# Prompt attention in units of one prompt and a pair of heads, its accumulators read in place, and a part of the rotation on GpSimd

## The edit

The attention of the prompts of both layers goes through one new function. A unit is now one prompt and a pair of heads: 256 columns for each of two heads, so that both heads lie side by side in one bank. Two banks (4 and 5) are used in turn. VectorE copies only the sums out of the accumulator; the product with the reciprocal reads the accumulator in PSUM, and a bank is free when that product is done. In layer 1, VectorE does only the sine product of the rotation of the latent queries; the cosine product and the sum run on GpSimd. The reciprocals of the last two units of layer 1 are issued on ScalarE after the first exponential of the latent attention.

```diff
-        def prompt_attention(units, bufs, fill, lag=2):
...
+        def joint_attention(units, pt, rt, fill, lag=2):
+            W, n, npt = SEQ, len(units), len(pt)
+            base_pv, base_fin, base_rl, base_cp = hp_pv.n, hp_fin.n, hp_rl.n, cp_sum.n
+            hs = []
+            for t, un in enumerate(units):
+                un["acc"] = hold(4 + t % 2, by=hp_fin, at=base_fin + t + 1, told=False)
+                hs.append(hold(2 * (t % 2), wide=True))
+            def ja_scores(t):
+                un, h = units[t], hs[t]
+                for s_, k in un["ready"]:
+                    T.wait_ge(s_, k)
+                room(h)
+                for kt in range(2):
+                    for half in range(2):
+                        ins = T.matmul(banks[h.b + half][:, W * kt:W * kt + W], un["k"](half, kt), un["q"](half), start=True, stop=True)
+                ins.then_inc(h.full, 1)
+            def ja_values(t):
+                un, h = units[t], hs[t]
+                acc = banks[un["acc"].b]
+                room(un["acc"])
+                for kt in range(2):
+                    for half in range(2):
+                        ins = T.matmul(acc[:, W * half:W * half + W], un["v"](kt, half), pt[t % npt][:, half, kt, :],
+                                       start=(kt == 0 and half == 0), stop=(kt == 1), skip_group_check=True)
+            def ja_tensor():
+                for t in range(n):
+                    ja_scores(t)
+                        ja_values(t - lag)
+                    ja_values(t)
+            def ja_fin(t, one):
+                r_ = rt[t % 2]
+                A.wait_ge(cp_sum.sem, base_cp + t + 1)
+                A.activation(r_, r_, AF.Ln).then_inc(own_act.sem, own_act.one())
+                A.activation(r_, r_, AF.Exp, scale=-1.0).then_inc(hp_rl.sem, one)
+            def ja_scalar():
+                for t in range(n):
+                    h = hs[t]
+                    A.wait_ge(h.full, h.at)
+                    if t >= npt:
+                        A.wait_ge(hp_pv.sem, base_pv + t - npt + 1)
+                    A.activation(pt[t % npt][:].rearrange("p i h w -> p i (h w)"), ps[:, h.b:h.b + 2, :], AF.Exp, scale=units[t]["scale"]
+                                 ).then_inc(h.empty, 1)
+                    fill[1](t)
+                    if t >= lag + 1:
+                        ja_fin(t - lag - 1, hp_rl.one())
+                ja_fin(n - lag - 1, hp_rl.one())
+            def ja_sums(t):
+                un, r_ = units[t], rt[t % 2]
+                acc = banks[un["acc"].b]
+                V.wait_ge(hp_pv.sem, base_pv + t + 1)
+                if t >= 2:
+                    V.wait_ge(hp_fin.sem, base_fin + t - 1)
+                if un["sink"] is None:
+                    V.tensor_copy(r_[0:64], acc[64:128, 0:W])
+                    V.tensor_copy(r_[64:128], acc[0:64, W:2 * W]).then_inc(cp_sum.sem, cp_sum.one())
+                    return
+                s0, s1 = un["sink"]
+                V.tensor_scalar_add(r_[0:64], acc[64:128, 0:W], esink[64:128, s0:s0 + 1])
+                V.tensor_scalar_add(r_[64:128], acc[0:64, W:2 * W], esink[0:64, s1:s1 + 1]).then_inc(cp_sum.sem, cp_sum.one())
+            def ja_scale(t):
+                un, r_ = units[t], rt[t % 2]
+                acc = banks[un["acc"].b]
+                V.wait_ge(hp_rl.sem, base_rl + t + 1)
+                V.tensor_tensor(un["out"][0:64], acc[0:64, 0:W], r_[0:64], ALU.mult)
+                V.tensor_tensor(un["out"][64:128], acc[64:128, W:2 * W], r_[64:128], ALU.mult).then_inc(hp_fin.sem, hp_fin.one())
+            def ja_vector():
+                for t in range(n + lag + 1):
+                        fill[2](t)
+                    if 0 <= t - lag < n:
+                        ja_sums(t - lag)
+                    if t >= lag + 1:
+                        ja_scale(t - lag - 1)
+            def ja_pool():
+                for t in range(n + 1):
+                    fill[3](t)
+            ja_tensor()
+            ja_scalar()
+            ones = [hp_rl.one() for t in range(n - lag, n)]
+            ja_vector()
+            ja_pool()
+            return lambda: [ja_fin(n - lag + i, one) for i, one in enumerate(ones)]
...
-        units = prompt_units(4, lambda m, half, a, b: Qap[64 * half:64 * half + 64, m, a:b],
-                             lambda m, half, a, b: Kap[64 * half:64 * half + 64, a:b],
-                             lambda m, t, half: Vap[:, t, 64 * half:64 * half + 128], SC_A, lambda m: OTp[:, m, :],
-                             lambda m: [(hq[m].empty, hq[m].done), (p_kb.sem, 1), (p_vb.sem, 2)])
-        units += prompt_units(4, lambda m, half, a, b: Qbp[0:96, 2 * m + half, a:b],
-                              lambda m, half, a, b: Kbp[0:96, 2 * m + half, a:b],
-                              lambda m, t, half: Vbp[:, t, m, 64 * half:64 * half + 128], SC_B, lambda m: OTp[:, 4 + m, :],
-                              lambda m: [(hn[m].empty, hn[m].done), (hpq[m // 2].empty, hpq[m // 2].done),
-                                         (hkb[m].empty, hkb[m].done), (hvb[3].empty, hvb[3].done), (p_kb.sem, 2)])
+        units = []
+        for m in range(4):
+            for s_ in range(2):
+                units.append(dict(scale=SC_A, sink=None, out=OTp[:, m, s_ * SEQ:s_ * SEQ + SEQ],
+                                  q=lambda half, m=m, a=s_ * SEQ: Qap[64 * half:64 * half + 64, m, a:a + SEQ],
+                                  k=lambda half, kt, a=s_ * SEQ: Kap[64 * half:64 * half + 64, a + kt * 128:a + kt * 128 + 128],
+                                  v=lambda kt, half, s_=s_: Vap[:, 2 * s_ + kt, 64 * half:64 * half + 128],
+                                  ready=[(hq[m].empty, hq[m].done), (p_kb.sem, 1), (p_vb.sem, 2)]))
+        for m in range(4):
+            for s_ in range(2):
+                units.append(dict(scale=SC_B, sink=None, out=OTp[:, 4 + m, s_ * SEQ:s_ * SEQ + SEQ],
+                                  q=lambda half, m=m, a=s_ * SEQ: Qbp[0:96, 2 * m + half, a:a + SEQ],
+                                  k=lambda half, kt, m=m, a=s_ * SEQ: Kbp[0:96, 2 * m + half, a + kt * 128:a + kt * 128 + 128],
+                                  v=lambda kt, half, m=m, s_=s_: Vbp[:, 2 * s_ + kt, m, 64 * half:64 * half + 128],
+                                  ready=[(hn[m].empty, hn[m].done), (hpq[m // 2].empty, hpq[m // 2].done),
+                                         (hkb[m].empty, hkb[m].done), (hvb[3].empty, hvb[3].done), (p_kb.sem, 2)]))
         V.wait_ge(n_out.sem, NP.out0 + 8)
-        pair_attention(units, True, npt=4, rt=tm[0:2])
+        pt0 = [mem.alloc("pt%d" % i, [2, 2, SEQ], BF16) for i in range(4)]
+        joint_attention(units, pt0, [tm[i][:, 0:SEQ] for i in range(2)], [lambda t: None] * 4)()
+        mem.free("pt0", "pt1", "pt2", "pt3")
         V.wait_ge(hp_fin.sem, hp_fin.n)
         hm = hold(5, by=mod_add, at=12, told=False)
         for k in range(8, 12):
@@ -1583,7 +1594,7 @@
         norm_apply(NW[0], 0, 0, 1, hfw[:, :, 0:384])
         V.wait_ge(mod_add.sem, 12)
         NF = Norm(lambda c: xTp[:, c, :], TP, bank=4, own=rsp)
-        out_p = project_out(woute, ld_woe, [dict(ready=(hp_fin.sem, 8), OT=lambda kc: OTp[:, kc, :], x=lambda m: xTp[:, m, :],
+        out_p = project_out(woute, ld_woe, [dict(ready=(hp_fin.sem, 16), OT=lambda kc: OTp[:, kc, :], x=lambda m: xTp[:, m, :],
...
-        def s1_turn(i, between=None):
+        def s1_turn(i):
             c0, o, n, out = tiles[i]
             t = turns[i]
             q, w1, w2 = temps()
@@ -2197,14 +2208,30 @@
             V.tensor_tensor(w2[:, 0:n], banks[t.hp.b][:, 0:n], tab1[:, 1, o:o + n], ALU.mult).then_inc(t.hp.empty, 1)
             V.tensor_tensor(w1[:, 0:n], qgf[t.r % 2][:, 0:n], tab1[:, 0, o:o + n], ALU.mult).then_inc(own_dve.sem, own_dve.one())
             V.wait_ge(own_dve.sem, own_dve.n)
-            if i < len(kcs):
-                V.tensor_tensor(out[0], w1[0:64, 0:n], w2[0:64, 0:n], ALU.add)
-                V.tensor_tensor(out[1], w1[64:128, 0:n], w2[64:128, 0:n], ALU.add).then_inc(rp_done.sem, rp_done.one())
-            else:
-                V.tensor_tensor(out, w1[:, 0:n], w2[:, 0:n], ALU.add).then_inc(rp_done.sem, rp_done.one())
+            V.tensor_tensor(out[0], w1[0:64, 0:n], w2[0:64, 0:n], ALU.add)
+            V.tensor_tensor(out[1], w1[64:128, 0:n], w2[64:128, 0:n], ALU.add).then_inc(rp_done.sem, rp_done.one())
             tt_last[q] = t2_last[0] = (rp_done.sem, rp_done.n)
-            if between is not None:
-                between()
+
+        def s1_sin(i):
+            c0, o, n, out = tiles[i]
+            t = turns[i]
+            V.wait_ge(t.hp.full, t.hp.at)
+            V.wait_ge(rp_done.sem, t.r - 1 if i >= 4 else turns[1].r + 1)
+            V.tensor_tensor(sn[i % 2][:, 0:n], banks[t.hp.b][:, 0:n], tab1[:, 1, o:o + n], ALU.mult).then_inc(t.hp.empty, 1)
+
+        def s1_rest(i):
+            c0, o, n, out = tiles[i]
+            t = turns[i]
+            w1 = t1[i % 2]
```

(61 more changed lines are left out.)

## The computation

```python
SEQ = 256; HEAD_DIM = 64; N_HEADS_A = 8; N_HEADS_B = 8; N_HEADS_C = 16

def softmax_attend(q, k, v, scale, bias=None, sink=None):
    s = jnp.einsum('bqhgd,bthd->bhgqt', q, k, preferred_element_type=jnp.float32) * scale
    if sink is not None:
        sk = jnp.broadcast_to(sink.astype(jnp.float32)[None, :, :, None, None], s.shape[:-1] + (1,))
        p = jax.nn.softmax(jnp.concatenate([s, sk], axis=-1), axis=-1)[..., :-1]
    else:
        p = jax.nn.softmax(s, axis=-1)
    return jnp.einsum('bhgqt,bthd->bqhgd', p.astype(v.dtype), v)

def apply_rope(x, cos, sin):          # latent queries and keys of layer 1
    x1 = x[..., 0::2].astype(jnp.float32)
    x2 = x[..., 1::2].astype(jnp.float32)
    out = jnp.stack([x1 * c - x2 * s, x1 * s + x2 * c], axis=-1).reshape(x.shape)
    return out.astype(x.dtype)
```

## Where the time went without the edit

| stretch of the profile (us from the start) | PE busy | DVE busy | ACT busy | granted clock |
|---|---|---|---|---|
| prompt attention of layer 0, 95.7 to 120.8 (25.1 us) | 15.59 | 22.73 | 18.59 | 0.84 |
| its end, modulation and squares, 120.8 to 127.2 (6.4 us) | 6.37 | 4.83 | 3.43 | 0.56 |
| prompt attention of layer 1, 895 to 934 (39 us) | 27.73 | 29.73 | 26.72 | 1.00 |
| turn to the latent attention, 934 to 944 (10 us) | 3.58 | 4.83 | 5.96 | 0.74 |
| whole span | 1156.1 (88%) | 717.9 (54%) | 759.7 (58%) | 0.958 |

### One profiled run, no edit

How to read it: one execution, slowest core, us unless ns; L and a number is a source line. 1 busy time by engine, 2 the same in 40 slices (tenths; PEclk the granted TensorE clock), 3 DMA queues, 4 the chain that set the end, 5 groups by cost and what they waited for, 6 DMA issues and landing times.

```text
span 1318.2 us, 26264 instructions; the slowest of 8 cores (1310.7 to 1318.2 us)
## 1 busy us (share of the span) xinstructions
PE 1156.1 (88%) x8290; PEld 737.7 (56%) x8348; DVE 717.9 (54%) x1302; ACT 759.7 (58%) x1232; POOL 144.4 (11%) x219
## 2 busy tenths in 40 slices
PE   2577787779999999999999999997679999898997
PEld 1234344347888888645555555456444555647886
DVE  0358466654355443486666611267666888437743
ACT  2466566558999999573443411367576776434431
POOL 2040203221000000000000001000001221101100
PEclk9987888789999999999999999999888999999999
DMA  9991402127543942355343063360203555808911
GB/s 177 177 202 38 125 21 100 52 43 150 97 75 72 161 93 54 68 95 96 65 65 62 4 124 64 67 113 1 45 1 50 96 97 97 148 1 168 157 30 65
DMA packets 33680, 112.63 MB, mean 85 GB/s; under 512 B 5264, under 2 KB 12336, under 8 KB 32400
## 3 DMA queue, kind: packets, MB, share of 16 engines
q0 software_dynamic: 22752, 86.30, 38.5%
q1 hardware_dynamic: 10384, 24.25, 6.1%
q10 hardware_dynamic: 416, 0.40, 0.1%
HBM read 188.43 MB, written 5.85 MB: 147 GB/s over the span
## 4 chain that ended last, share of the span: by engine, by line
PE 74%; DVE 8%; issue 7%; ACT 6%; DMA 3%; POOL 1%; DVEq 0%; ACTq 0%; another core or an unknown queue 0%; POOLq 0%
PE ps L1915 18%; PE ps L1992 12%; PE ps L1121 8%; PE ps L1109 8%; PE ps L2316 5%; PE ps L1392 3%; PE ps L1303 3%; DMA w<-w_mod 3%; PE ps L968 2%; PE ps L956 2%; PE ps L652 2%; DVE tm L481 1%; PE ps L447 1%; PE ps L1363 1%; PE ps L2092 1%
## 5 line engine op out<-in xcount | busy, mean ns | idle before, releaser
L1154 ACT ACTIVATE pt<-ps 128x1024 bf16<-128x1024 f32 x240 | 221.5, 1113 | 9.1 <-PE ps L1109 8.1
L1915 PE MATMUL ps<-h2s,wup 128*128 128x385 bf16 (+3 forms) x1408 | 197.5, 300 | 5.3 <-DMA wup<-w_up_r 2.1
L1915 PEld LDWEIGHTS ps<-h2s,wup 128*128 128x128 bf16 x1408 | 136.8, 97 | 65.1 <-issue 7.5
L1928 ACT ACTIVATE ct<-ps,consts 128x384 f32<-128x384 f32 (+2 forms) x110 | 71.2, 649 | 136.1 <-PE ps L1915 96.8
L1004 ACT ACTIVATE pt<-ps 128x518 bf16<-128x518 f32 (+5 forms) x160 | 86.6, 567 | 39.9 <-PE ps L968 37.7
L1953 DVE SCALAR_TENSOR_TENSOR ct<-ps,consts,ct 128x258 f32<-128x258 f32 (+3 forms) x110 | 64.9, 590 | 70.5 <-ACT ct L1928 70.4
L1992 PE MATMUL ps<-actT,wdn 128*128 128x384 bf16 (+1 forms) x521 | 99.1, 347 | 0.4
L2316 PE MATMUL ps<-h2p,wup 128*128 128x512 bf16 x337 | 88.3, 388 | 4.9 <-DVE ct L2338 2.4
L440 ACT ACTIVATE sqr<-xTs 128x384 bf16<-128x384 f32 (+2 forms) x64 | 30.0, 471 | 103.5 <-DVE xTs L1264 103.3
L1264 DVE SCALAR_TENSOR_TENSOR xTs<-ps,mod,xTs 128x384 f32<-128x384 f32 (+2 forms) x64 | 35.0, 551 | 97.0 <-PE ps L1992 76.4
L447 PE MATMUL ps<-sqr,onesb 128*128 128x384 bf16 (+4 forms) x135 | 43.5, 341 | 40.9 <-ACT sqr L440 32.1
(11 more groups left out here) (266 smaller groups left out, 2121.4 us busy)
## 6 DMA issues: line engine op xcount, KB each, us to landing
wup<-w_up_r POOLq DMA_DIRECT2D x66, 512.0 KB, 5.8
wa<-w_mod POOLq DMA_DIRECT2D x36, 512.0 KB, 8.9
wdn<-w_down_r POOLq DMA_DIRECT2D x8, 704.0 KB, 9.2
wdx<-w_down_r POOLq DMA_DIRECT2D x8, 704.0 KB, 14.1
wm<-w_mod POOLq DMA_DIRECT2D x8, 512.0 KB, 15.4
woute<-w_out_e POOLq DMA_DIRECT2D x2, 2048.0 KB, 26.4
xTs<-xc SPq DMA_DIRECT2D x2, 1536.0 KB, 26.8
xab<-xc SPq DMA_DIRECT2D x4, 768.0 KB, 6.2
```

What stands on the lines that cost most here:

```text
L1154: A.activation(pt[q % npt][:].rearrange("p i h w -> p i (h w)"), ps[:, h.b:h.b + 2, :], AF.Exp, scale=units[u]["scale"]).then_inc(h.empty, 1)
L1915: ins = T.matmul(banks[h.b][:, 0:c1 - c0], wup[q % 4][:, kc, w0:w0 + 128], U["h"][:, kc, c0:c1], start=(kc == 0), stop=(kc == 7))
L1928: A.activation(ct[i % 4][:, 0:v1 - v0], banks[hg.b][:, s_:s_ + v1 - v0], AF.Identity, bias=cb[:, jj:jj + 1], scale=cw[:, jj, 1:2]).then_in ...
```

## Forecast, written ahead of the run

VectorE and accumulator-bank hand-over were taken to set the pace in both stages, with TensorE waiting. Layer 0 +14 us (+12, -2, +4) and layer 1 -8.5 us on 1323.5 gave about 1329 us, range 1315 to 1340 us.

## On the chip

Run time went up by 1.4%.

| | time, us (median) | ratio to before, 95% interval |
|---|---|---|
| before, same chip | 1324.14 | |
| after | 1339.60 | 1.0145 (1.0102 to 1.0187) |

The medians differ by 15.5 us, 1.2%. One of the four runs on either side took over 1480 us, in a slower state of the chip, and the ratio leaves these two runs out. The forecast was 5.5 us slower; 1339.6 us lies at the very top of its range. The span of the slowest core in the profile went from 1318.2 (core 0) to 1337.4 us (core 1).

The account below looks back on a forecast made before the run.

Parts of the forecast that it names:

- the mechanism: Both prompt attention stages: VectorE and the hand-over of accumulator banks set the pace, and TensorE waits.
- The closed chain: Both layers: values of t, sums of t, product of t-1, values of t+1 form one loop, 2.7 us a unit.
- TensorE's price on the chain in layer 0: Four value matmuls in each unit's chain, priced at 0.60 us within 2.7 us a unit.
- 12 for the pace: Layer 0 attention: two units take 5.4 us where a pair of heads took 3.8; +12 us over eight pairs.
- an earlier start: Layer 0 attention: starting earlier takes 2 us off the +12 us loss.
- more if TensorE gets less than the 0.84 of clock that it had: Layer 0: loss above +14 us if TensorE, idle more often, gets less clock; no size given.
- forecast 2.7: Chain time of one unit: 0.60 us value matmuls, 1.72 us copies and products, about 0.35 us hand-overs.
- The tail: Behind layer 0's attention: modulation and squares, 1.85 + 4.69 us, now wait for the last product; about +4 us.
- Layer 1: Prompt attention and turn to latent attention: 4 to 5 us plus another 4 us gained, together -8.5 us.
- pace and turn: Layer 1: shorter units gain 4 to 5 us; latent attention no longer waiting for both last reciprocals, another 4 us.
- The rival of the prediction: Order closes no chain; ScalarE sets 1.9 us a unit in layer 0, 2.3 in layer 1; 1311 us; no separate chance.
- GpSimd was faster than forecast: Layer 1: GpSimd has two operations of about 1.0 us a unit and stays just under the pace.

## Review

### Why the prediction was wrong

**The direction and the mechanism were right, the size was not.** The prediction said 5.5 us slower; the kernel was 15.5 us slower (ratio 1.0145, interval 1.0102 to 1.0187), and 1.0122 in a second measurement. The main cause of the slowdown is that in layer 0 the values of a unit wait for the product of the unit two before it, whose bank they reuse, and that this product stands in VectorE's order behind the sums of the unit between. With two more banks for the accumulators in layer 0 and nothing else changed, a unit takes 1.85 us instead of 3.18, and the kernel is faster than before the change (ratio 0.9954, interval 0.9929 to 0.998).

**The closed chain.** The prediction built it from values, sums, the previous unit's product and the values again, with ln and exp the only work that the second bank hides. The trace shows exactly these pieces, 1.18 + 0.89 + 0.86 + 0.25 = 3.18 us, with no slack. The Trainium skill, "PSUM — Partial Sum Buffer", section "Summary: rules for kernel authors", advises to guard PSUM by bank with semaphores and to aim matmuls at a different bank from the one that is being read. The kernel does both, with two banks in turn, and the trace agrees: TensorE starts on a bank 0.25 us behind its last reader. What four banks show is how many such banks the pace needs when the reader's queue runs behind.

**The step that failed: TensorE's price on the chain in layer 0.** The prediction took the four value products at 0.60 us from a row of layer 1, where the granted clock was 1.00, and applied that to layer 0. There the clock was 0.50 and the same four products took 1.01 us. So a unit cost 3.18 us and not 2.7, and over the fourteen full steps from the first product to the last that is 0.48 x 14 = 6.7 us. The attention of layer 0 grew by 17.1 us (37.3 to 54.4) where 10 had been summed, 12 for the pace less 2 for an earlier start. In the traces the first product came 5.2 us sooner behind the first scores (13.1 to 7.9 us) and the way from the first product to the last grew by 21.8 us (24.3 to 46.1), 16.6 us in all core by core. The text said "more if TensorE gets less than the 0.84 of clock that it had" and left that without a number, although the rows before the change already showed 0.84 with TensorE busy 15.6 of 25.1 us, and 0.56 in the stretch behind it. That this is a cost and not just a sign was shown by adding three matmuls that nobody reads to each unit: the clock rose to 0.96, the value products fell to 0.60 us, and a unit took 2.77 us, within 0.1 us of the forecast 2.7, with more work on TensorE. The attention then took 49.2 us, 5.2 us less. The two levels seen there are 1.2 and 2.4 GHz. The Trainium skill says in "TensorE: Matmul & The Clock Gate", section "Part 1: The HAM clock gate", that "the default state is throttled, and activity releases the throttle"; the trace agrees, 0.50 with TensorE waiting between short bursts and 0.96 with the waits filled.

**The tail.** That the modulation and the squares would stand behind the last product was right; 4 us were forecast, 5.7 measured (1.3 to 7.0 us between the last product and the projection). With their results put into banks that were free during the attention, the tail took 3.8 us.

**Layer 1.** Forecast 8.5 us of gain, measured 6.0 us in the change and 5.6 us with layer 1's part alone (that kernel took 1314.5 against 1319.6 us before). Even that holds some luck. From the prompts' first scores to the first value product of the latent attention, where pace and turn should have paid, it took 57.4 us before and 53.1 us after (medians of the cores): 4.3 us. The unit takes 2.90 us and not 2.7: the sums carry the sink logit there and take 0.49 us each, not 0.43, and TensorE's four products reach VectorE after 0.78 us. The gain in pace is 0.31 us a unit, 4.3 us over fourteen units. The forecast had 4 to 5 us for it, but its own 2.7 us would have given 7, so this term came out by luck. The scores of the latent attention no longer wait for the last reciprocals, as forecast, 5.83 us of waiting became 0.52; but the values of the last two units waited 1.76 and 2.30 us for a bank, and the latent attention's first value products 2.07 us. Some 2 us more came later, inside the latent attention, where the forecast had nothing. There TensorE waits 5.0 us in both kernels, and on core 5 the granted clock over the same ten us of work behind it was 0.67 before and 0.89 after. Why it came back sooner was not tested.

**The sum.** +17.1 and +5.7 us in layer 0, -6.0 us in layer 1, and a stage that began 1.5 us earlier give +15.3 us. That this lies so near the 15.5 us measured is in part chance, since the first is a median over cores and the second goes by the slowest core. On the median core the work between the projection and layer 1 gave 1.4 us back and the work behind layer 1 0.9 us, where the forecast had none, and 13.1 us were left. On the slowest, cores 0 and 1 ran behind layer 0's attention at a granted clock of 0.81 where the others had 0.98 to 1.00, and lost 5 to 11 us against them. The kernel before has runs with such a lag as well, 1321.6 to 1323.9 us against 1316.1 to 1317.3 without. On that chip, where neither side had it, the change cost about 16 us (1332.0 to 1332.9 us). So the lag does not explain the miss.

**The rival of the prediction** was that ScalarE would set the pace at 1.9 us a unit, 2.3 us in layer 1, and the kernel would come out at 1311 us, 12.5 us faster. With two banks it did not happen. With four banks in layer 0 a unit there took 1.85 us, set by VectorE, and the kernel was about 6 us faster than before (median 1316.5 against 1321.9 us). Layer 1 kept two banks and its 2.90 us; what four banks would give there was not tried.

### What to carry to other kernels

When an accumulator is finished in place, its bank is held until the last reader is through, so follow one bank around: writer, first reader, whatever stands ahead of the last reader in its engine's queue, and back. If that loop is longer than the busiest engine's work for a unit, more banks help and a faster operation off the loop doesn't; reordering the queue may only move the loop, as it did here (2.87 us a unit with the product issued ahead of the next unit's sums). A matmul time taken from another stage is good only at the same granted clock: where a change makes TensorE wait more, price the loop at both levels.

### What the runs showed of the hardware that was not expected

Adding matmuls made the stage shorter. Three more 128x512 matmuls for each unit raised the granted clock from 0.50 to 0.96 and took 5.2 us off the attention of layer 0 (54.4 to 49.2 us).

GpSimd was faster than forecast. Its 128x259 product of two fp32 operands took 686 ns and the sum to bf16 734 ns, where the same shape in the latent attention of before had taken 1014 ns; the same product had taken VectorE 418 ns (median). The Trainium skill, "GPSIMD Engine Reference", section "Elementwise — side-by-side cycle accounting", has GpSimd at 1.96 times VectorE's time for a long fp32 sum; here it was about 1.6 times for the product. What set the 1014 ns was not tried.

Cores need not get the same clock. In the first profile of the changed kernel, cores 0 and 1 had 0.81 from 160 to 180 us where the other six had 0.98 to 1.00, and the same 128x512 products took 435 to 438 ns against 377 to 380 ns on core 2.
